# Sparse attention of a decoder layer: five waits reordered, the threshold search bracketed by group maxima, transposed masks copied out by ScalarE

**Profile.** The page is one execution under the profiler, slowest core; times in us unless marked ns, Lnnn a source line. Parts: engine busy times, 40 slices in busy tenths (PEclk is TensorE's granted clock), DMA queues, the critical chain, the costliest instruction groups (busy, mean ns, idle before and its releaser), DMA issues.

```text
span 2125.7 us, 29720 instructions; the slowest of 8 cores (2115.9 to 2125.7 us)
## 1 busy us (share of the span) xinstructions
PE 1860.6 (88%) x9472; PEld 849.3 (40%) x9472; DVE 951.9 (45%) x1460; ACT 915.9 (43%) x1502; POOL 414.1 (19%) x525
## 2 busy tenths in 40 slices
PE   1999996778787888888995977999899999999999
PEld 0777543222222232322442434444344444444444
DVE  2788321677585949489499101115511111111111
ACT  2888344456676767677651532464211111111000
POOL 0244643110101010100112110015322121212200
PEclk9999998797899999989997988999999999999999
DMA  9458761331130101011002567723465634645591
GB/s 208 168 194 224 120 109 45 45 50 20 31 40 11 21 11 21 11 20 21 6 3 38 80 105 102 111 40 60 60 99 83 96 60 67 96 76 99 103 218 76
DMA packets 136371, 162.00 MB, mean 76 GB/s; under 512 B 5920, under 2 KB 120864, under 8 KB 131616
## 3 DMA queue, kind: packets, MB, share of 16 engines
q0 software_dynamic: 113760, 94.83, 31.7%
q1 hardware_dynamic: 17568, 55.81, 8.3%
q10 hardware_dynamic: 4896, 9.46, 1.2%
HBM read 242.33 MB, written 12.58 MB: 120 GB/s over the span
## 4 chain that ended last, share of the span: by engine, by line
PE 72%; DVE 11%; issue 6%; DMA 5%; ACT 4%; POOL 2%; DVEq 0%; ACTq 0%; POOLq 0%; SPq 0%
PE ps L336 43%; PE ps L969 7%; DVE junkb L1031 6%; PE ps L915 5%; PE ps L953 4%; PE ps L1069 2%; PE ps L1071 2%; PE ps L1085 2%; PE ps L1084 2%; DMA wkv<-w_in 2%; DMA wl<-w_in 2%; ACT relu L982 2%; PE ps L417 1%; DVE xs L559 1%; POOL diag L993 1%
## 5 line engine op out<-in xcount | busy, mean ns | idle before, releaser
L336 PE MATMUL ps<-hT,wl 128*128 128x512 bf16 x2048 | 469.0, 384 | 18.6 <-DMA wl<-w_in 18.6
L1031 DVE TENSOR_SCALAR_CACHE_REDUCE junkb<-S,bis 128x512 uint8<-128x512 f32 (+7 forms) x160 | 418.0, 2613 | 19.9 <-DVE bis L1035 1.0
L982 ACT ACTIVATE relu<-ps 128x1024 bf16<-128x1024 f32 x288 | 289.9, 1024 | 134.0 <-PE ps L969 86.0
L336 PEld LDWEIGHTS ps<-hT,wl 128*128 128x128 bf16 x2048 | 202.2, 99 | 266.4 <-issue 31.3
L1612 ACT ACTIVATE sg<-ps 128x512 f32<-128x512 f32 x96 | 57.2, 597 | 435.3 <-PE ps L336 435.2
L915 PE MATMUL ps<-hT,wf 128*128 128x512 bf16 x768 | 230.6, 402 | 0.9 <-ACT osb L1099 0.9
L953 PE MATMUL ps<-ikT,iqb 64*128 64x512 bf16 x576 | 123.8, 428 | 111.8 <-ACT relu L982 68.0
L969 PE MATMUL ps<-relu,diag 128*128 128x512 bf16 x576 | 190.9, 416 | 0.6 <-ACT relu L982 0.6
L1092 ACT ACTIVATE P<-ps 128x512 bf16<-128x512 f32 x288 | 165.4, 597 | 56.6 <-PE ps L1085 56.5
L1628 DVE TENSOR_TENSOR sg<-ps,sg 128x512 f32<-128x512 f32 x64 | 44.3, 692 | 287.1 <-PE ps L336 287.1
L953 PEld LDWEIGHTS ps<-ikT,iqb 64*128 64x128 bf16 x576 | 31.6, 94 | 248.1 <-issue 247.4
(11 more groups left out here) (194 smaller groups left out, 2215.2 us busy)
## 6 DMA issues: line engine op xcount, KB each, us to landing
wl<-w_in POOLq DMA_DIRECT2D x18, 2048.0 KB, 16.7
x<-xall SPq DMA_DIRECT2D x32, 1024.0 KB, 5.0
wf<-w_in POOLq DMA_DIRECT2D x16, 1024.0 KB, 10.3
wq<-w_in POOLq DMA_DIRECT2D x4, 2048.0 KB, 25.0
wl<-w_mkv POOLq DMA_DIRECT2D x4, 2048.0 KB, 28.3
wl<-w_out POOLq DMA_DIRECT2D x4, 2048.0 KB, 17.8
xo<-xown SPq DMA_DIRECT2D x32, 256.0 KB, 7.2
y<-ot ACTq DMA_DIRECT2D x32, 256.0 KB, 4.1
```

Source lines behind the costliest of these rows:

```text
L336: i = e.matmul(self.bank(b)[:, 0:n], lhsT=lhs(k), rhs=rhs(k), start=(k == 0), stop=(k == kc - 1))
L982: e.activation(out=self.relu[n % 2], in_=self.psum[:, b0:b0 + 2, :], func=AF.Relu).then_inc(self.ACT.mark("relu", i, n), 1)
L1031: e.tensor_scalar(out=self.junkb[:, 0:nk], in0=Sv, scalar1=mid, scalar2=0.0, op0=ALU.is_ge, op1=ALU.add, accum_out=cnt).then_inc(DVE.mark( ...
```

**Old kernel.**

- median of 3 runs: 2127.11 us (2126.99 to 2169.4)
- profiled run: 2127.36 us, its span 2125.7 us (slowest core)
- spans of the cores: 2115.9 to 2125.7 us
- granted TensorE clock of the cores, as a share of 2.4 GHz: 0.952 to 0.956
- TensorE busy over the span: 1860.6 us (88%)
- VectorE, ScalarE, GpSimd busy: 951.9, 915.9, 414.1 us
- the sparse stage: from about 357 to 1242 us

**Computes.**

```python
iq = partial_rope(i_q)            # 16 indexer heads of 64
ik = partial_rope(layer_norm(i_k))
rel = relu(einsum('bthd,bsd->bths', iq, ik) * 64 ** -0.5)
score = einsum('bth,bths->bts', iw, rel)          # iw = i_w / 4
score = where(key_pos <= t, score, -inf)
_, sel = top_k(score, 256)        # 256 keys for each query
logits = einsum('btngd,btsnd->btngs', q, k[sel]) * 128 ** -0.5
logits = where(sel <= t, logits, -inf)
o = einsum('btngs,btsnd->btngd', softmax(logits), v[sel])
y_b = (o * silu(b_z)) @ w_branch_b
```

**Patch.** It does this:

1. `diag` of block i + 1 is made at the end of index phase i (tick "diag"), those of blocks 0 and 1 first of all.
2. SP loads `iqb` of block i + 2 ahead of `qb` of block i, so no `iqb` stands behind a wait for attention.
3. The silu or gelu of a unit comes one step later ("filled" is held back behind the next index step and, if there is one, its score copy), and the load of the next weights is issued ahead of GpSimd's part of the unit.
4. There is a third relu buffer; it takes the room of two of the four `zr` buffers.
5. Two `negc` buffers; VectorE no longer waits for the transpose in between, up to 2 chunks. As they share room with the output of the count, the first count of a search waits until the masks of the block before are transposed.
6. The transposed mask is copied by ScalarE, one index step (or four fill products) behind the transpose; odd chunks use bank 7, or 4 in the last two blocks.
7. For blocks 1 to 7 the search starts from the maxima of 256 groups of keys (keys j, j + 256, ...): their maximum and their minimum bracket the threshold. The number of iterations stays 20. Block 0 does as before.
8. The units are spread anew, and blocks from 2 on have none in their first eight steps.

Cut to its core:

```diff
+        self.negc = [m.tile(f"negc{i}", [1024], BF16) for i in range(2)]
         self.qb.append(m.tile("qb1", [8, 128], BF16))
-        self.zr = [m.tile(f"zr{i}", [512], BF16) for i in range(4)]
+        self.zr = [m.tile(f"zr{i}", [512], BF16) for i in range(2)]
+        zr_top = m.top
+        self.relu.append(m.tile("relu2", [2, 512], BF16))
+        m.top = zr_top
+        self.zr += [m.tile(f"zr{i}", [512], BF16) for i in range(2, 4)]
...
+        self.gmax = m.tile("gmax", [TOPK], F32)
...
-    FILL = (2, 2, 4, 4, 4, 5, 6, 5, 16)
+    FILL = (2, 4, 2, 3, 4, 5, 6, 7, 15)
...
+        first = 8 if i >= 2 else 0
+        steps = 8 * (i + 1) - first
         ticks = [("prod0", i, 0)]
-        f = 0
+        f, done, copies = 0, [], []
         for n, (c, p) in enumerate(self.idx_steps(i)):
             ticks.append(("idx", i, n))
             if p == 0 and c > 0:
                 ticks.append(("S", i, c - 1))
             if n == 0 and i >= 3:
                 ticks.append(("fin", i - 3, 1))
+            ticks += copies
+            copies = []
             if p % 2 == 1 and masks:
                 ticks.append(masks.pop(0))
-            while f * steps < (n + 1) * nu * 16:
+                copies = [("maskc",) + ticks[-1][1:]]
+            ticks += done
+            done = []
+            while f * steps < (n + 1 - first) * nu * 16:
                 ticks += self.fill_ticks(u0 + f // 16, f % 16)
+                if f % 16 == 15:
+                    done = [ticks.pop()]
                 f += 1
-        return ticks + [("S", i, i)]
+        return ticks + [("S", i, i)] + done + ([("diag", i + 1, 0)] if 1 <= i < NB - 1 else [])
...
             if self.fill_load(u) != self.fill_load(u + 1) and self.fill_load(u) + 2 < 16:
                 ticks.append(("wf", self.fill_load(u) + 2, 0))
+            ticks.append(("filled", u, 0))
...
+        order = [("diag", 0, 0), ("diag", 1, 0)] + self.idx_ticks(0) + self.idx_ticks(1)
...
+                        copies = [("maskc",) + order[-1][1:]]
                     order += self.fill_ticks(u1 - 2 + f // 16, f % 16)
+                    if f % 8 == 3:
+                        order += copies
+                        copies = []
...
-        for i in range(NB):
-            if i >= 2:
-                e.wait_ge(*self.PE.at("masked", i - 2))
-            e.dma_start(out=self.iqb[i % 2], in_=self.iq_d[i].rearrange("p (c t) -> p c t", c=8)).then_inc(self.IQ[i % 2].mark(i), 16)
-            if i >= 2:
-                e.wait_ge(*self.PE.at("sum", i - 2, 8 * (i - 1) - 1))
-            e.dma_start(out=self.qb[i % 2], in_=self.q_d[i].rearrange("p (c t) -> p c t", c=8)).then_inc(self.Q[i % 2].mark(i), 16)
+        for i in range(NB + 2):
+            if i < NB:
+                if i >= 2:
+                    e.wait_ge(*self.PE.at("masked", i - 2))
+                e.dma_start(out=self.iqb[i % 2], in_=self.iq_d[i].rearrange("p (c t) -> p c t", c=8)).then_inc(self.IQ[i % 2].mark(i), 16)
+            q = i if i < 2 else i - 2
+            if i < 2 or q >= 2:
+                if q >= 2:
+                    e.wait_ge(*self.PE.at("sum", q - 2, 8 * (q - 1) - 1))
+                e.dma_start(out=self.qb[q % 2], in_=self.q_d[q].rearrange("p (c t) -> p c t", c=8)).then_inc(self.Q[q % 2].mark(q), 16)
...
-        back = self.idx_back(i, n, 2)
+        back = self.idx_back(i, n, 3)
...
+        return self.relu[(4 * i * (i + 1) + n) % 3]
...
-        e.tensor_reduce(out=hi0, in_=Sv, axis=AX.X, op=ALU.max).then_inc(DVE.mark("hi", i), 1)
-        ls = slice(i * 512, (i + 1) * 512)
-        e.tensor_scalar(out=self.lmin, in0=S[:, ls], scalar1=-1.0e29, scalar2=2.0e30, op0=ALU.is_lt, op1=ALU.mult).then_inc(DVE.mark("lm", i), 1)
-        e.wait_ge(*DVE.at("lm", i))
-        e.tensor_tensor(out=self.lmin, in0=self.lmin, in1=S[:, ls], op=ALU.add).then_inc(DVE.mark("lm2", i), 1)
-        e.wait_ge(*DVE.at("lm2", i))
-        e.tensor_reduce(out=lo0, in_=self.lmin, axis=AX.X, op=ALU.min).then_inc(DVE.mark("lo", i), 1)
+        if i == 0:
+            e.tensor_reduce(out=hi0, in_=Sv, axis=AX.X, op=ALU.max).then_inc(DVE.mark("hi", i), 1)
+            e.tensor_scalar(out=self.lmin, in0=Sv, scalar1=-1.0e29, scalar2=2.0e30, op0=ALU.is_lt, op1=ALU.mult).then_inc(DVE.mark("lm", i), 1)
+            e.wait_ge(*DVE.at("lm", i))
+            e.tensor_tensor(out=self.lmin, in0=self.lmin, in1=Sv, op=ALU.add).then_inc(DVE.mark("lm2", i), 1)
+            e.wait_ge(*DVE.at("lm2", i))
+            e.tensor_reduce(out=lo0, in_=self.lmin, axis=AX.X, op=ALU.min).then_inc(DVE.mark("lo", i), 1)
+        else:
+            e.tensor_reduce(out=self.gmax, in_=Sv.rearrange("p (j g) -> p g j", g=TOPK), axis=AX.X, op=ALU.max).then_inc(DVE.mark("gmax", i), 1)
+            e.wait_ge(*DVE.at("gmax", i))
+            e.tensor_reduce(out=hi0, in_=self.gmax, axis=AX.X, op=ALU.max).then_inc(DVE.mark("hi", i), 1)
+            e.tensor_reduce(out=lo0, in_=self.gmax, axis=AX.X, op=ALU.min).then_inc(DVE.mark("lo", i), 1)
         e.wait_ge(*DVE.at("lo", i))
-        if i > 0:
-            e.tensor_reduce(out=tmp, in_=S[:, 0:i * 512], axis=AX.X, op=ALU.min).then_inc(DVE.mark("lo2", i), 1)
-            e.wait_ge(*DVE.at("lo2", i))
-            e.tensor_tensor(out=lo0, in0=lo0, in1=tmp, op=ALU.min).then_inc(DVE.mark("lo3", i), 1)
-            e.wait_ge(*DVE.at("lo3", i))
...
+            if i >= 1 and k == 0:
+                e.wait_ge(*self.PE.at("mT", i - 1, (4 * i + 7) // 8 - 1))
...
-        for c8 in range((nt + 7) // 8):
-            n8 = min(8, nt - c8 * 8)
-            if c8 > 0:
-                e.wait_ge(*self.PE.at("mT", i, c8 - 1))
-            e.tensor_scalar(out=self.negc[:, 0:n8 * 128], in0=S[:, c8 * 1024:c8 * 1024 + n8 * 128], scalar1=thr, scalar2=-30000.0, op0=ALU.is_lt, op1=ALU.mult).then_inc(DVE.mark("negc", i, c8), 1)
-            e.wait_ge(*self.PE.at("mT", i, c8))
-            if i >= 1 and c8 == 0:
-                e.wait_ge(*self.PE.at("sum", i - 1, 8 * i - 1))
-            pb = self.bank_bf(self.banks.of(("mT", i, c8)))
-            e.tensor_copy(out=self.negmT[:, c8 * 8:c8 * 8 + n8, :], in_=pb[:, 0:n8 * 128].rearrange("p (c t) -> p c t", c=n8)).then_inc(DVE.mark("negmT", i, c8), 1)
+        n8s = [min(8, nt - c8 * 8) for c8 in range((nt + 7) // 8)]
+        for c8, n8 in enumerate(n8s):
+            if c8 >= 2:
+                e.wait_ge(*self.PE.at("mT", i, c8 - 2))
+            e.tensor_scalar(out=self.negc[c8 % 2][:, 0:n8 * 128], in0=S[:, c8 * 1024:c8 * 1024 + n8 * 128], scalar1=thr, scalar2=-30000.0, op0=ALU.is_lt, op1=ALU.mult).then_inc(DVE.mark("negc", i, c8), 1)
+    def act_mask(self, e, i, c8):
+        e.wait_ge(*self.PE.at("mT", i, c8))
+        n8 = min(8, 4 * (i + 1) - c8 * 8)
+        if i >= 1 and c8 == 0:
+            e.wait_ge(*self.PE.at("sum", i - 1, 8 * i - 1))
+        pb = self.bank_bf(self.banks.of(("mT", i, c8)))
+        e.activation(out=self.negmT[:, c8 * 8:c8 * 8 + n8, :], in_=pb[:, 0:n8 * 128].rearrange("p (c t) -> p c t", c=n8), func=AF.Copy).then_inc(self.ACT.mark("negmT", i, c8), 1)
...
-        b, before = self.banks.take(("mT", i, c8), (self.DVE, "negmT", i, c8), 6)
+        b, before = self.banks.take(("mT", i, c8), (self.ACT, "negmT", i, c8), (6, 7 if i < NB - 2 else 4)[c8 % 2])
...
-        e.wait_ge(*self.DVE.at("negmT", i, kt // 8))
+        e.wait_ge(*self.ACT.at("negmT", i, kt // 8))
```

More of the change, by code:

```diff
@@ L252, in plan @@
         self.lmin = m.tile("lmin", [512], F32)
-        self.negc = m.tile("negc", [1024], BF16)
+        m.top = junk_top
+        self.negc = [m.tile(f"negc{i}", [1024], BF16) for i in range(2)]
         self.qb.append(m.tile("qb1", [8, 128], BF16))
-        self.zr = [m.tile(f"zr{i}", [512], BF16) for i in range(4)]
+        self.zr = [m.tile(f"zr{i}", [512], BF16) for i in range(2)]
[3 more added lines that the diff above has]
+        self.zr += [m.tile(f"zr{i}", [512], BF16) for i in range(2, 4)]
         small_top = m.top
@@ L827, in idx_ticks @@
         masks = self.mask_ticks(i - 2) if i >= 2 else []
-        steps = 8 * (i + 1)
+        first = 8 if i >= 2 else 0
+        steps = 8 * (i + 1) - first
         ticks = [("prod0", i, 0)]
-        f = 0
+        f, done, copies = 0, [], []
         for n, (c, p) in enumerate(self.idx_steps(i)):
@@ L846, in fill_ticks @@
         if k == 15:
-            ticks.append(("filled", u, 0))
             if self.fill_load(u) != self.fill_load(u + 1) and self.fill_load(u) + 2 < 16:
                 ticks.append(("wf", self.fill_load(u) + 2, 0))
+            ticks.append(("filled", u, 0))
         return ticks
@@ L861, in dsa_order @@
     def dsa_order(self):
-        order = self.idx_ticks(0) + self.idx_ticks(1)
+        order = [("diag", 0, 0), ("diag", 1, 0)] + self.idx_ticks(0) + self.idx_ticks(1)
         u0, nu = sum(self.FILL[:NB]), self.FILL[NB]
@@ L921, in act_fill @@
         e.wait_ge(*self.PE.at("fill", u))
-        if kind == 2 and u >= 36:
-            e.wait_ge(*self.POOL.at("gated", u - 4))
```

(19 more changed lines are left out.)

1 line of the change is left out of this document (removed).

**Outcome.** New time over old: 0.9741, so faster.

The changed kernel takes 2071.58 us in the median of 4 runs (2070.23 to 2270.88), the one before 2127.05 beside it: ratio 0.9741, 95% interval 0.9722 to 0.976. That is 55.5 us less, where 63.5 were forecast. In some executions the cores of one die run at a lower clock and the time is longer (the 2270.88 above, which the ratio leaves out), and in some of the experiments a pair of cores was some 0.9% longer; where that widens an interval, the ratio of the least times stands beside it (for the change itself 2070.23 / 2125.94 = 0.9738).

The account below looks back on a forecast made before the run. TensorE was taken to set the pace up to the mask of block 6, then VectorE's search 7. Terms -17.1 -15.2 -26.1 -4 -25 +12.2 +9.1 +3.5 +8 -8.9 = -63.5 took 2127.1 to 2064 us; range 2035 to 2098.

Parts of the forecast that it names:

- likeliest case: Whole kernel: the forecast itself, 2064 us, with its own range 2040 to 2085 and chance 0.71.
- Diag: TensorE's diag waits in the index phases: all but the first (6.69 us) vanish, -17.1 us.
- silu: Relu waits behind a unit's silu: deferral cuts them to 0.7 us, 1.3 more with table load; -26.1 us, bounds 0 and 54.
- copies: 12 mask copies on ScalarE inside the index phases, 1.02 us each: +12.2 us, bounds 0 and 12.
- bare steps: First eight steps of blocks 2 to 7, unfilled and bound by relu: 48 x 0.19 = +9.1 us, bounds 0 and 35.
- Clock: Eight index phases: 25 of 57.6 us lost full-speed time returns as diag, iqb and silu waits vanish; bounds 0 and 45.
- Late early searches: Masks 0 and 1: TensorE arrives before searches 0 and 1 end, +8 us, bounds 0 and 20.
- Bracket: Search 7: first count 11.8 instead of 20.7 us behind mask 6, -8.9 us, gain bounds 4.5 to 8.9.
- rival 3: Bracket's group reduction takes twice its time from the stride: +4.4 us at search 7, +1.2 at search 1; 2070, chance 0.06.
- Rival 1: Relu waits: the silu wait only moves and the third buffer buys nothing; 26.1 and 4 go, 2094 us, chance 0.10.
- Rival 2: Index phases: clock stays low, no clock term (+25), 48 unfilled steps at 1.6 us (+26); 2115 us, chance 0.09.
- rival 4: The 216 two-fill steps: clock falls there too, 1.07 us each; 2231 us if half of them, chance 0.04.

Follow-up runs that it names:

- the early diag 2: Changed kernel with diag of block 2 made between phases 0 and 1, before phase 1 instead of behind it: ratio 0.9739 [0.9724, 0.9753].
- the fills in all steps: Changed kernel with fill units spread over all steps of blocks 2 to 7, masks in one bank: ratio 0.9699 [0.968, 0.9718].

**Why the prediction came out as it did.**

The time, 2071.6, lies 8 us above the 2064 forecast and within the likeliest case's own range. That it came so near is in part luck, as errors of both signs cancelled (see the end of this section). Its frame held: TensorE to mask 6, search 7 from there, and a fixed tail, 50.2 + 6.6 = 56.8 for 56.9 measured at mask 7. Term by term:

- **Diag, forecast -17.1, measured -11.5.** This step failed at one block. I let GpSimd compute diag i+1 "in attention i-2", but between phases 1 and 2 there is no attention: diag 2 is issued directly ahead of phase 2, and 5.68 us of wait stayed. It cost nothing in the end, as the early diag 2 shows, because search 0 and 1 are the bound there: the wait moved to the masks.
- **iqb, -15.2, right.** No such wait is left, and putting it back cost 14.9 us at mask 7, for 15.7 us of wait behind mask 1.
- **Relu waits: silu, third buffer, copies, bare steps, -26.1 - 4 + 12.2 + 9.1 = -8.8; the waits fell by 7.1** (68.0 to 60.9). The waits behind a silu are 0.73 and 2.15, for 0.7 and 2.0 forecast. But the sum is right by its whole and not by its terms: the copies cost 17.7 us up to mask 6, where 12.2 was my term and my upper bound (each takes 1.5 us from the phases and not 1.02), and the third buffer, put at 4, is worth about nothing.
- **Bare steps, +9.1 at 1.05 a step: the step missed its size.** The head of phase 7 should have lasted 8 x 1.05 + 3 copies of 1.02 + 1.1 to start = 12.6 us; it lasts 17.5. With 1.6 a step, my upper bound, it is 17.0, but the split is another: without the copies the head takes 13.0, so three copies are 4.5 and the eight steps 11.9, 1.5 each. Much of the head runs at the low clock, which I had for a rival. What it costs in the end, with the fills that are then packed elsewhere, is the 9 to 12 us of the fills in all steps; that this is near my term is chance, as it has clock in it. The Trainium skill, "TensorE: Matmul & The Clock Gate" (A second HAM failure mode: psum-queue depth-cycling), says that small idles between groups of matmuls make the clock swing. Here the bare heads (0.62 to 0.80) agree with it, the filled steps with a gap of 0.7 us per unit (0.98) don't.
- **Clock, -25, measured -20.8; its reason was half wrong.** I expected 0.95 or more in phases 3 to 7, and they have 0.85, 0.94, 0.91, 0.92 and 0.95. I spread the term over the diag, iqb and silu waits alike. With the silu put back, the clock alone costs 35 us, with iqb put back hardly any. So the silu's deferral carries the clock, and the bare steps and the copies at phase starts give some of it back. Its two terms, 26.1 and a share of 25, were mis-sized as a pair: 64 is what they measure when taken out of the changed kernel.
- **Units, +3.5, right.** Four moved gave 3.4 to 3.9 each.
- **Late early searches, +8, measured +6.6.** Mask 1 waits 6.6, mask 0, for which I had forecast a wait too, not at all, and no block from 2 to 5 waits.
- **Bracket, -8.9, measured -6.6.** The first count comes 14.1 us behind mask 6, for 11.8 in my sum. The size that was off is the reduction: 7.20 for 4.41, since the stride costs; with contiguous groups it is 12.0. Of the 6.6 only about 2 are the group maxima's own; 3.9 are the copies', which VectorE no longer makes ahead of search 7. Small as it is, rival 3's mechanism took place. The Trainium skill, "SBUF — State Buffer" (Door 1: The DMA port swizzle), had said that an access which crosses to a new short line pays a penalty; the trace agrees, with 7.20 against 4.41 us, and the contiguous row that I took was the wrong neighbour.

Rival 1 (the wait only moves) is refuted by 0.73 in place of 1.97. Rival 2 holds at the heads of the phases alone; with 0.98 in the filled steps, rivals 2 and 4 fall as wholes. Up to mask 6 the measured terms sum to 44.5 (11.5 + 15.2 + 7.1 + 20.8 - 3.5 - 6.6), and 50.2 were gained; the 5.7 between them I can't place.

The parts undone one at a time give another account. At mask 7 they are worth 62.4 (silu), 0.9 (third buffer), 5.6 (diag), 14.9 (iqb), -0.7 (bracket), -13.8 (copies) and -11.9 (bare steps), 57.4 together, where 56.2 were gained. So the deferred silu alone brings more than the whole gain, and the copies and bare steps take back 26 of it. The forecast had 55 for the silu, the third buffer and all of the clock, where the first two are worth 63; it took off 21 for copies and bare steps, where they cost 26; and it had 18 for the bracket and for diag less the late searches, where they are worth 5. In part these errors cancelled. No run undoes the second negc buffer by itself.
